# A mixture-of-experts layer on one core: experts in units of one, two or three, and slot lists made by TensorE from one-hot columns

**Trace summary.** One profiled execution on the slowest core, in us unless ns is written; L12 is line 12 of the kernel. 1 busy time (PEld: TensorE's weight loads), 2 busy tenths in 40 slices (PEclk: granted clock), 3 DMA queues, 4 the chain that ended last, 5 costly groups with the idle time before them and its releaser, 6 DMA issues.

```text
span 1108.1 us, 16999 instructions
## 1 busy us (share of the span) xinstructions
PE 947.8 (86%) x6853; PEld 497.1 (45%) x6853; DVE 350.9 (32%) x749; ACT 228.3 (21%) x475; POOL 167.9 (15%) x173
## 2 busy tenths in 40 slices
PE   4799999879998999999799797978798787978864
PEld 1464454458886854554333342323333232333322
DVE  1105486866455643552111111101111011101117
ACT  2212544323241412311111111111111011101102
POOL 0001005311160100017121110111101110111000
PEclk9898999999898999989899898989899898989888
DMA  9972550000313044516979999999999999999636
GB/s 373 392 299 76 190 195 1 0 2 4 123 49 118 4 166 199 231 49 262 390 296 420 424 424 420 421 415 382 423 357 417 360 424 370 390 391 373 268 141 276
DMA packets 49984, 291.35 MB, mean 263 GB/s; under 512 B 13616, under 2 KB 15680, under 8 KB 29280
## 3 DMA queue, kind: packets, MB, share of 16 engines
q1 hardware_dynamic: 38048, 270.72, 60.8%
q0 software_dynamic: 11856, 19.52, 4.8%
HBM read 287.64 MB, written 24.00 MB: 281 GB/s over the span
## 4 chain that ended last, share of the span: by engine, by line
PE 50%; DMA 35%; DVE 9%; issue 2%; POOL 1%; ACT 1%; SPq 1%; DVEq 0%; POOLq 0%; ACTq 0%
PE ps L1676 45%; DMA arena<-in_w 28%; PE ps L1679 5%; DMA arena<-expert_rows 2%; DMA arena<-in_w_in 2%; POOL slot_lists L703 1%; DMA arena<-in_w_ada 1%; DMA adarow<-h_scratch,arena 1%; DVE arena L1167 1%; DMA arena<-slot_lists 1%; DVE arena L1455 1%; DVE arena L1396 1%; DVE arena L426 1%; DVE arena L1433 0%; DVE arena L1257 0%
## 5 line engine op out<-in xcount | busy, mean ns | idle before, releaser
L1676 PE MATMUL ps<-arena 64*64 64x32 f32 (+9 forms) x5576 | 750.4, 375 | 100.7 <-DMA arena<-in_w 72.7
L1676 PEld LDWEIGHTS ps<-arena 64*64 64x64 f32 (+3 forms) x5576 | 356.7, 154 | 428.4 <-issue 360.9
L1499 DVE TENSOR_TENSOR arena<-arena,ps 128x256 f32<-128x256 f32 x41 | 17.2, 421 | 364.3 <-ACT arena L1025 364.3
L1679 PEld LDWEIGHTS ps<-const,arena 128*128 128x128 f32 x509 | 64.2, 173 | 54.2 <-issue 46.4
L1025 ACT ACTIVATE arena<-ps 128x256 f32<-128x256 f32 x41 | 15.7, 383 | 350.6 <-PE ps L1676 350.6
L1679 PE MATMUL ps<-const,arena 128*128 128x128 f32 x509 | 83.0, 294 | 2.9 <-DVE arena L1140 0.9
L688 POOL DMA_INDIRECT expert_rows<-arena x19 | 18.9, 997 | 238.1 <-DVE arena L1517 237.7
L688 POOL DMA_INDIRECT expert_rows<-modrow,arena x19 | 19.1, 1007 | 210.6 <-DVE modrow L1517 210.3
L1167 DVE SCALAR_TENSOR_TENSOR arena<-ps,col,arena 128x127 f32<-128x127 f32 (+1 forms) x60 | 24.9, 414 | 66.2 <-ACT arena L794 64.2
L1676 PE MATMUL ps<-arena,small 128*32 128x512 f32 x192 | 29.1, 698 | 14.6 <-DMA arena<-in_w_ada 14.5
L1676 PE MATMUL ps<-arena,const 128*128 128x384 f32 (+1 forms) x60 | 20.9, 498 | 16.2 <-DMA arena<-expert_rows 15.4
(11 more groups left out here) (230 smaller groups left out, 617.1 us busy)
## 6 DMA issues: line engine op xcount, KB each, us to landing
arena<-in_w SPq DMA_DIRECT2D x64, 2048.0 KB, 28.0
arena<-in_wd SPq DMA_DIRECT2D x64, 1024.0 KB, 29.0
arena<-in_w_ada SPq DMA_DIRECT2D x24, 1024.0 KB, 6.5
arena<-expert_rows SPq DMA_DIRECT2D x6, 1536.0 KB, 14.6
arena<-in_w_in SPq DMA_DIRECT2D x3, 2048.0 KB, 20.6
arena<-in_w_out SPq DMA_DIRECT2D x8, 512.0 KB, 5.3
arena<-mod_scratch SPq DMA_DIRECT2D x8, 512.0 KB, 7.7
arena<-in_w_in SPq DMA_DIRECT2D x1, 3072.0 KB, 23.0
```

The source lines that it names most:

```text
L1499: dve.tensor_tensor(hid[n % 2], sgl[n % 2], ps[:, 2 + n % 2, FF:2 * FF], ALU.mult).then_inc(sem("hid"), 1)
L1676: return pe.matmul(out, lhsT, rhs, start=start, stop=stop, skip_group_check=True)
L1679: return pe.transpose(out, in_, ident[0:n, 0:n])
```

**Starting point.**

| | before |
|---|---|
| median of 3 runs | 1102.24 us (1101.24 to 1110.58) |
| span of the profiled execution | 1108.1 us |
| PE busy | 947.8 us (86%) |
| DMA moved | 291.35 MB, mean 263 GB/s; packets under 512 B: 13616 |
| direct loads of the 2 MB pieces (`in_w`) | 64, issue to landing 28.0 us |
| direct loads of the 1 MB pieces (`in_wd`) | 64, issue to landing 29.0 us |
| chain that ended last | PE 50%, DMA 35%, DVE 9% |
| matmuls with weight tiles 128x32, an earlier stage (`arena,small 128*32`) | 192 records, mean 698 ns, 29.1 us busy |

**Task.**

```python
D_MODEL, N_EXPERTS, TOP_K, EXPERT_FF = 1024, 64, 6, 256     # 384 tokens

def moe(h, p):
    x2 = h.reshape(-1, h.shape[-1])
    scores = jax.nn.sigmoid((x2 @ p['router_w']).astype(f32))
...
    _, eidx = lax.top_k(jnp.where(emask > 0, biased, -jnp.inf), TOP_K)
    wsel = jnp.take_along_axis(scores, eidx, axis=-1)
    wsel = wsel / jnp.sum(wsel, axis=-1, keepdims=True) * ROUTED_SCALE
    gates = jnp.sum(jax.nn.one_hot(eidx, N_EXPERTS, dtype=f32) * wsel[..., None], axis=-2)

    def expert(acc, e):
        wg, wu, wd, ge = e
        y = (jax.nn.silu(x2 @ wg) * (x2 @ wu)) @ wd
        return acc + ge[:, None] * y, None

    routed, _ = lax.scan(expert, jnp.zeros_like(x2), (p['expert_wg'], p['expert_wu'], p['expert_wd'], gates.T))
    shared = (jax.nn.silu(x2 @ p['shared_wg']) * (x2 @ p['shared_wu'])) @ p['shared_wd']
    return (routed + shared).reshape(h.shape)
```

**Patch.** The 64 ranked experts are now 12 with 128 rows, 32 with 64 rows and 20 with 32 rows. Ten units hold three experts (64 + 32 + 32 rows), eleven hold two, twelve hold one: 33 units, in the order triple, pair, single. A triple's matmuls are written as four column groups of 32 rows, where the 64-row expert takes two. The lists come no longer by way of DRAM: TensorE transposes positions and gates, orders their columns by load, and for each unit multiplies one-hot slot columns (VectorE) by token numbers and gates; VectorE writes the result into the list, some units ahead of its gather. The 18 indirect transfers remain only in a branch for experts with more tokens than rows.

```diff
-N_STATIC, N_SINGLE = 4, 12
-N_PAIR = (E_N - N_SINGLE) // 2
-N_UNIT = N_SINGLE + N_PAIR
+N_STATIC, N_SINGLE, N_MID, N_SMALL = 4, 12, 32, 20
+N_TRIPLE = N_SMALL // 2
+N_PAIR = (N_MID - N_TRIPLE) // 2
+N_UNIT = N_SINGLE + N_TRIPLE + N_PAIR
...
 def unit_order():
...
+    while any(kinds.values()):
+        for kind in "TPS":
+            if kinds[kind]:
+                plan.append(kinds[kind].pop(0))
...
+def new_lists(n):
+
+    if n in (2, 3):
+        return (N_STATIC + 2 * (n - 2), N_STATIC + 2 * (n - 2) + 1)
+    m = STEPS[n][1] + 7
+    return (m,) if n > S_LAST and m < N_UNIT else ()
...
             def gather(n):
                 if n >= 4:
                     pool.wait_ge(sem("xt2"), n - 3)
+                if n >= N_STATIC:
+                    pool.wait_ge(sem("slist"), n - N_STATIC + 3)
...
-            pool.wait_ge(sem("d_list"), 16)
-            for k in range(TT * TOP_K):
-                pool.indirect_dma_start(out=list_d, out_offset=bass.IndirectOffsetOnAxis(ap=desti[:, k:k + 1], axis=0),
-                                        in_=rec[:, k, :], in_offset=None, bounds_check=N_LIST - 1,
-                                        oob_is_err=False).then_inc(sem("d_list"), 16)
             scatter(0)
-            pool.wait_ge(sem("d_list"), 16 * (TT * TOP_K + 1))
-            pool.dma_start(lists, list_d[0:OVER].rearrange("(p u) w -> p u w", p=P)).then_inc(sem("d_list"), 16)
-            pool.wait_ge(sem("d_list"), 16 * (TT * TOP_K + 2))
...
-            for t in range(TT):
-                own(dve.tensor_tensor(sel[:, t], rep(q[:, t, :], TOP_K), wide(kplace[:, t, :], E_N), ALU.is_equal))
-                by_choice(t, posx)
-                own(dve.tensor_reduce(dest[:, t, :], oht, AX.X, ALU.add))
-                by_choice(t, gate)
-                own(dve.tensor_reduce(gk[:, t, :], oht, AX.X, ALU.add))
...
+            def slots_of(m):
+
+                n = m - N_STATIC
+                if n >= 2:
+                    dve.wait_ge(sem("made"), n - 1)
+                at = UNITS[m][1]
+                for j, (o, w) in zip(at, slots(at)):
+                    ins = dve.tensor_tensor(oh[m % 2][:, :, o:o + w], rep(iota1[:, 0:w], TT), wide(p1_at[:, :, j], w),
+                                            ALU.is_equal)
+                ins.then_inc(sem("oneh"), 1)
+
+            def list_of(m, last):
+
+                dve.wait_ge(sem("made"), last - N_STATIC + 1)
+                at = UNITS[m][1]
+                for i, (o, w) in enumerate(slots(at)):
+                    c = MADE + 12 * (m % 4) + 3 * i
+                    dve.tensor_scalar(lists[o:o + w, m, 0:2], ps[o:o + w, 7, c:c + 2], NONE, None, ALU.add)
+                    ins = dve.tensor_copy(lists[o:o + w, m, 2:3].bitcast(F32), ps[o:o + w, 7, c + 2:c + 3])
+                ins.then_inc(sem("slist"), 1)
...
+            def parts_of(at):
+
+                if len(at) == 2:
+                    return [(i, slice(64 * i, 64 * i + 64)) for i in range(2)]
+                return [(i, slice(32 * g, 32 * g + 32)) for g, i in enumerate((0, 0, 1, 2))]
...
+                if n == 3:
+                    pe.wait_ge(sem("rank"), 11)
...
                 for c in range(KC):
-                    for i in range(2):
-                        r = slice(64 * i, 64 * i + 64)
+                    for i, r in parts_of(at):
                         ins = mm(ps[r, 2 + n % 2, :], xgT[m % 2][:, c, r], s13(at[i] % NSLOT)[:, c, :],
                                  c == 0, c == KC - 1)
...
+            def experts_t():
+
+                pe.wait_ge(sem("rank"), 7)
+                for t in range(TT):
+                    tr(ps[:, 7, t * P:(t + 1) * P], pq[:, t].rearrange("p a e -> p (a e)"))
+                tr(ps[:, 7, 384:512], gate[:, 0:2, :].rearrange("p t e -> p (t e)"))
...
+            def by_load():
+
+                pe.wait_ge(sem("rank"), 9)
+                for t in range(TT):
+                    for par in range(2):
+                        mm(ps[:, (7, 3)[par], 64 * t:64 * t + 64],
+                           by_expert[halves[par], t * P:(t + 1) * P], place[halves[par], :])
...
+            def made(m, told):
+
+                pe.wait_ge(sem("oneh"), m + 1)
+                pe.wait_ge(sem("slist"), 2 + told - N_STATIC)
+                at = UNITS[m][1]
+                c = MADE + 12 * (m % 4)
+                for t in range(TT):
+                    ins = mm(ps[:, 7, c:c + 3 * len(at)], oh[m % 2][:, t, :],
+                             vals_at[:, t, at[0]:at[-1] + 1, :].rearrange("p r w -> p (r w)"), t == 0, t == TT - 1)
+                ins.then_inc(sem("made"), 1)
...
             for n in range(2, N_STEP):
                 kind, m = STEPS[n]
                 up_step(n)
+                if n == 2:
+                    experts_t()
                 if kind == "E" and m + 1 < N_UNIT:
                     tokens_t(m + 1)
+                begun = new_lists(n - 1) if n > 2 else ()
+                for u in begun:
+                    made(u, begun[0])
                 down_step(n - 1)
+                if n == 2:
+                    by_load()
                 hid_step(n)
```

More of the change, by code:

```diff
@@ L32 @@
 BIG = 1 << 20
-N_STATIC, N_SINGLE = 4, 12
-N_PAIR = (E_N - N_SINGLE) // 2
-N_UNIT = N_SINGLE + N_PAIR
-OVER = P * N_UNIT
-N_LIST = OVER + T * E_N
+N_STATIC, N_SINGLE, N_MID, N_SMALL = 4, 12, 32, 20
+N_TRIPLE = N_SMALL // 2
+N_PAIR = (N_MID - N_TRIPLE) // 2
+N_UNIT = N_SINGLE + N_TRIPLE + N_PAIR
+N_LIST = T * E_N
+NONE, MADE = 4096.0, 448
 NSLOT = 5
 def unit_order():
-    plan = [(r,) for r in range(N_STATIC)]
[L49 to L57, removed]
+    mid, small = N_SINGLE, N_SINGLE + N_MID
+    second = mid + N_TRIPLE + N_PAIR
+    kinds = {"S": [(r,) for r in range(N_STATIC, N_SINGLE)],
+             "T": [(mid + t, small + t, small + N_TRIPLE + t) for t in range(N_TRIPLE)],
+             "P": [(mid + N_TRIPLE + k, second + k) for k in range(N_PAIR)]}
+    plan = [(r,) for r in range(N_STATIC)]
+    while any(kinds.values()):
+        for kind in "TPS":
+            if kinds[kind]:
+                plan.append(kinds[kind].pop(0))
     out, at = [], 0
     for ranks in plan:
-        out.append((ranks[0], ranks, tuple(range(at, at + len(ranks)))))
+        out.append((ranks, tuple(range(at, at + len(ranks)))))
         at += len(ranks)
@@ L65, with slots @@
 UNITS = unit_order()
-LOADS = [(n, r) for n, (_, ranks, _) in enumerate(UNITS) for r in ranks]
+LOADS = [(n, r) for n, (ranks, _) in enumerate(UNITS) for r in ranks]
+def slots(at):
+    return {1: ((0, 128),), 2: ((0, 64), (64, 64)), 3: ((0, 64), (64, 32), (96, 32))}[len(at)]
 STEPS = [("S", 0), ("S", 1), ("E", 0), ("S", 2)] + [("E", m) for m in range(1, N_UNIT)]
@@ L380, in program @@
         eq = ar(41160, 96).rearrange("p (t g k) -> p t g k", t=TT, g=8)
-        q = te(41160)
-        posx, emask = te(41352), te(41544)
+        pq = ar(41160, 384).rearrange("p (t a e) -> p t a e", t=TT, a=2)
+        q = pq[:, :, 1, :]
+        emask = te(41544)
         dest = ar(41736, 18).rearrange("p (t k) -> p t k", t=TT)
@@ L387, in program @@
         ix = ar(41844, 4).bitcast(I32)
-        sel = ar(41872, 1152).rearrange("p (t k e) -> p t k e", t=TT, k=TOP_K)
+        by_expert = ar(41872, 640)
+        oh = [a.rearrange("p (t s) -> p t s", t=TT) for a in (ar(41872, 3 * P), const[:, 576:960])]
+        vals_at = ar(42512, 576).rearrange("p (t r w) -> p t r w", t=TT, r=E_N)
+        p1_at = const[:, 128:320].rearrange("p (t r) -> p t r", t=TT)
+        sel = ar(6144, 1152).rearrange("p (t k e) -> p t k e", t=TT, k=TOP_K)
+        oht = ar(7296, 384).rearrange("p (k e) -> p k e", k=TOP_K)
+        posx = te(7680)
         onehot = [ar(41872 + P * i, P) for i in range(9)] + [ar(39600 + P * i, P) for i in range(3)]
@@ L400, in rk @@
             return early[0:parts, 3072 + at:3072 + at + n]
[L402 to L406, removed]
+        ranks_c = rk(0, 130)
+        keyr, keyc, ahead = rk(130, E_N, E_N), rk(194, 1, E_N), rk(196, E_N, E_N)
+        cap, capsm, rcol, place = rk(260, E_N), rk(324, E_N), rk(388, 1), rk(390, E_N)
+        expert_at = rk(454, E_N, 1).bitcast(I32)
+        pdif = rk(518, 192).rearrange("p (t e) -> p t e", t=TT)
         vals = rk(840, 48).rearrange("p (t s w) -> p t s w", t=TT, s=N_STATIC)
@@ L417, in unit_list @@
         def unit_list(m):
-            return slist[:, m, :] if m < N_STATIC else lists[:, UNITS[m][0], :]
+            return slist[:, m, :] if m < N_STATIC else lists[:, m, :]
         win = A["w_in"].rearrange("(p c) n -> p c n", c=KC)
@@ L565, in _ @@
                 sp.dma_start(Gf[:, s, :], mod_d[s, 5 * D:6 * D].partition_broadcast(P)).then_inc(sem("d_mb"), 16)
[L567 removed]
+            sp.wait_ge(sem("route"), 5)
             flag = sp.value_load(flagi[0:1, 0:1], min_val=0, max_val=1)
@@ L713, in _ @@
                 scatter(n)
-            pool.wait_ge(sem("route"), 7)
+            pool.wait_ge(sem("route"), 5)
             flag = pool.value_load(flagi[0:1, 0:1], min_val=0, max_val=1)
```

(109 more changed lines are left out.)

29 lines of the change are left out of this document (6 added, 23 removed).

**After the run.** Faster: a run takes 0.82% less time than it did.

| | before | after |
|---|---|---|
| median | 1108.73 us (6 runs, 1101.24 to 1110.86) | 1097.76 us (6 runs, 1092.97 to 1101.51) |
| ratio to before | | 0.9918, 95% interval 0.9894 to 0.9943 |
| span of the profiled execution | 1108.1 us | 1094.8 us |
| PE busy | 947.8 us | 907.2 us |
| PE idle for weights, `arena<-in_w`, 500 to 1050 us | 72.7 us in 21 waits | 107.6 us in 19 waits |

The account below looks back on a forecast made before the run. TensorE's order of steps was taken to bound the experts' stage until about 600 us, then the ring of weights. The sum was 1102 - 4 (list) - 4 (ring) = 1094 us, range 1070 to 1122.

Parts of the forecast that it names:

- 4 us ahead of the ring: Before the ring: dropping the 7.30 us list wait, less some 3 us of new list work, frees slots about 4 us earlier.
- 4 us in the ring: In the weight ring: about 25 us is lost in DMA dips; a lighter PE recovers say 8, with 4 us counted.
- the price of the new list work: Ahead of the ring: ten transposes, nine small matmuls and a VectorE chain were said to give back some 3 us.
- a lighter TensorE: In the ring: removing five units' PE work lets some of the loss in DMA dips go, say 8 us.
- The feared side effect: In the ring: three-slot units widen dips, each six-expert round stalls 2 to 3 us longer, giving 1125 us; slower by over 1%: 0.30.
- the dips in the DMA rate: In the ring: falls such as 215 GB/s at 808 us, just after a landing, while the up step holds the slots.
- Four strips at once: A triple's up step: column groups run side by side, so it takes 7 to 7.5 us, like a pair's 7.09 us.

Follow-up runs that it names:

- the other order at the end: Changed kernel, same 33 units: seven rounds of triple, pair, single, then triple, pair, triple, pair, triple, single, pair, pair; ratio to before 0.9948.

**Why the forecast time was right and two of its steps were not.**

The main cause of the measured gain is the three-expert units (triples: 64 + 32 + 32 rows in one pass). With them the ring of weights, the stage in which five buffer slots are refilled through one queue, takes 11 us less (493.2 to 482.2 us, from the first shared unit's up step to the last one). With the old lists and the new units alone the kernel took 0.9881 of the time before (interval 0.9859 to 0.9902); with the new lists and the old units 0.9997 (0.9976 to 1.0018). The forecast of 1094 us, against 1097.76 measured, was 1102 less 4 us ahead of the ring and less 4 us in the ring. That it came so near is in part luck: nothing was saved ahead of the ring and 11 us in it, two misses that cancel, and the time before, of six executions, is 1108.73 us where the sum began at 1102. The gain of 0.8% lies within 1%, an outcome that was given 0.28, less than the 0.42 for a gain of over 1%.

**Ahead of the ring: a saving of 4 us was forecast, none came.** The 7.30 us wait for the list by way of DRAM did go. The step that failed is the price of the new list work, put at some 3 us. Before and after, the distance from one up step of TensorE (PE) to the next, from the first fixed expert on, is by the starts of PE's rows:

| from, to | before, us | after, us |
|---|---|---|
| first fixed expert, to the last third of the shared expert | 12.23 | 15.75 |
| to the second fixed expert | 10.63 | 13.64 |
| to the third | 11.42 | 12.76 |
| to the fourth | 11.42 | 12.08 |
| to the first shared unit | 20.77 | 12.17 |

The first four grew by 8.5 us: transposes and matmuls of 0.7 to 1.3 us in each step, a wait of 1.99 us for VectorE, and the up step behind that wait (a window from 500 to 520 us has a granted clock of 0.91, part of it at the lower level of 1.2 GHz; before it is 1.00). The last one shrank by 8.6 us. All six kernels with lists made on the chip have this stretch at 66.4 us. Before it was 66.47 us, and in three other kernels with lists by way of DRAM, where the wait for the list was 5.0 to 7.2 us, 63.7 to 66.3 us, so the new lists may even have cost a little. A transfer's wait was turned into engine work of the same length on the engine that sets the pace there.

**In the ring: 4 us were forecast, from a lighter TensorE; 11 us came, and most of it not from that.** The step that failed is the cause. With matmuls put back into the triples, 52 us more of PE's busy time, the kernel still took 0.9911 of the time before (0.9893 to 0.9929), and its ring 485.1 us, 2.9 us more than without them. With transposes and matmuls of the old units left out, 27 us less of PE's busy time, the ring was 491.5 us, 1.7 us less than before. So the work of the five passes that PE is spared is worth up to 3 us of the 11. What PE gained turned into waiting: its idle time for the 2 MB pieces rose from 72.7 to 107.6 us.

**The feared side effect did not come.** The forecast expected triples to keep most of the dips in the DMA rate, as only two loads would be outstanding during a triple's up step, and named wider dips as the way to a slower kernel: a triple waits for three of five slots and frees none until its up step ends. One round of each kernel shows a narrower dip instead, and 424 GB/s during the triple's up step. Windows of before, from the landing that starts a pair's up step at 801.95 us on, then of after, from the landing that starts a triple's at 802.80 us:

```profile
801.95:807.95 6.00, 6.00 (x16) 2.00 (x18) 0.00 (x0) 0.00 (x0) 0.00 (x0) 0.52 0.97 406
807.95:813.95 6.00, 6.00 (x34) 2.58 (x32) 1.11 (x2) 0.98 (x2) 0.00 (x0) 1.00 0.59 227
813.95:863.79 49.84, 38.93 (x166) 16.80 (x163) 6.34 (x10) 6.78 (x14) 8.04 (x8) 0.99 1.00 409
```

```profile
802.80:810.80 8.00, 8.00 (x64) 2.38 (x64) 0.00 (x0) 0.00 (x0) 0.00 (x0) 0.82 1.01 424
810.80:814.80 4.00, 4.00 (x27) 2.62 (x20) 1.11 (x2) 0.98 (x2) 0.00 (x0) 1.00 0.74 252
814.80:854.81 40.01, 28.65 (x134) 12.48 (x133) 7.36 (x25) 4.84 (x10) 6.19 (x6) 0.90 0.99 408
```

Against the 424 GB/s of its best stretches the pair's dip loses 6 x (1 - 227/424) = 2.8 us, the triple's 4 x (1 - 252/424) = 1.6 us. One reason is in the queue, in the timeline of SyncE's issues right after the two up steps, before and after:

```profile
812.07 0.33 SPq L525 DMA_DIRECT2D arena<-in_w  x1
816.76 0.33 SPq L531 DMA_DIRECT2D arena<-in_wd  x1
```

```profile
811.49 0.33 SPq L546 DMA_DIRECT2D arena<-in_w  x1
812.58 0.43 SPq L552 DMA_DIRECT2D arena<-in_wd  x1
813.77 0.33 SPq L546 DMA_DIRECT2D arena<-in_w  x1
```

After the pair the queue puts out one 2 MB load, and the 1 MB behind it belongs to a slot of the pair ahead, whose down step ends 4.7 us later. After the triple, which a single precedes, the 1 MB and the next 2 MB are free to go. With the queue behind the first load made to wait for the down step as well, the changed kernel took 0.995 of the time before (0.9931 to 0.9969) and its ring 2 us more, so this is worth 2 us of the 11. With only the second and third slot held back it took 0.9912 (0.9885 to 0.9939), so filling three slots at once is not what counts.

**Where the 11 us show: the parts of a load land closer together.** The 2 MB of the last load were issued 531.5 us after the first fixed expert's up step in both kernels, and landed 11 us apart. Start and length of that load, before and after:

```profile
1019.63 28.02 DMA arena<-in_w
```

```profile
1017.48 16.98 DMA arena<-in_w
```

A load lands in 16 parts: its semaphore goes up 16 times, the kernel waits for all 16, and the trace has the time of each. Half of the parts of this load had landed 10.7 us after the issue in both kernels; the last came after 28.0 us before and after 17.0 us in the changed kernel. While the kernel before waits for the rest, most of the DMA engines are idle. Four microseconds shortly ahead of that landing, before and then after:

```profile
1040.00:1044.00 4.00, 2.96 (x9) 1.34 (x7) 0.78 (x2) 0.96 (x2) 0.00 (x0) 1.00 0.23 94
```

```profile
1028.00:1032.00 4.00, 2.15 (x18) 0.58 (x10) 0.75 (x1) 0.96 (x2) 0.67 (x1) 1.00 0.85 320
```

It is so all along the ring. For the loads issued from 600 to 1010 us the median time from the first part's landing to the last's is 20.2 us before and 11.2 us after. It is 19.9 to 20.4 us in three other kernels with the old units and 15.6 us in the one with the 1 MB loads moved back by one; it is 9.7 to 12.0 us in all six with triples. The bytes hardly come faster: from 100 to 255 of the 270.7 MB that the weights' queue moves it took 424.0 us before and 422.6 us after. (The changed kernel enters the ring 1.7 MB behind, at 81.8 in place of 83.5 MB, and has caught up 16 us later.) PE waits for the last part of a load, so the changed kernel can go on earlier with the same bytes moved.

**What stays open.** Why the parts land closer together with triples was not varied. It is not the lists (19.9 us with the new lists and the old units), and not PE's lighter work (9.7 us with the matmuls put back). Holding the queue back behind a triple's up step did not bring the 20 us back either (10.5 us), so the 2 us that this cost are another thing. Five passes fewer also mean five gathers and scatters fewer, of the same rows in all: their packets took 44.2 us before and 42.4 us after in the ring, as a mean over the 16 DMA engines, which is too little by itself for 11 us; whether they spread the parts was not tested. By the traces it is not the order of the last units.

**Four strips at once: held.** A triple's up step was forecast at 7 to 7.5 us and took 7.08 us, as long as a pair's (7.09) or a single's (7.03): four strips of 32 columns run side by side at no cost. The Trainium skill, "TensorE: Matmul & The Clock Gate", Part 3 on packing small matmuls, says that such tiles run concurrently in the array and gives a measured speedup of 2.38 times for three column tiles. This trace agrees, and has four at once in the 7.08 us, for float32 with 512 columns.

**What to carry to other kernels.**

In a stage that is bound by a ring of weight buffers, look at when the last part of a load lands and not at the rate alone: here the same bytes came at nearly the same pace, and the waits ended earlier as the parts landed 11 and not 20 us apart. Count too what the queue may issue without waiting right after a buffer is freed (2 us here). A lighter engine beside such a ring mostly gains idle time, here 35 us more of it. When a transfer's wait is replaced by work of the engine that sets the pace, price every insert by its rows, and the wait between engines and the lower clock behind it too: here 8.5 us for a saving of 8.6 us. And a run that comes out at the expected time still has to be read in the trace: moving the 1 MB loads back by one in the queue of the kernel before gave 0.9921 of its time, as expected of a shorter ring, but the ring was no shorter and most of the time was won ahead of it.

**What the runs showed of the hardware that was not expected.**

The 16 parts of one load of weights landed 20 us apart, as a median over the ring, in four kernels with units of one and two experts, and 10 to 12 us apart in six kernels with units of three, with nearly the same bytes moved in the same time (155 MB in 424.0 us before and in 422.6 us after).

Moving the 1 MB loads back by one in the weights' queue shortened a wait in quite another chain: PE's wait for the first shared unit's rows, behind the list read back from DRAM and the gather, fell from 7.30 us to 2.46 us in the profiled runs. The same wait was 7.23, 5.57 and 4.98 us in three other kernels whose lists went by way of DRAM, so it moves by itself by 2 us or so.

The part of the program ahead of the experts, the same code in all of them, ended up to 5.8 us apart in the traces of kernels that share everything up to the first triple (the first fixed expert's up step at 485.97 us after, at 491.76 us with the other order at the end). Differences of 3 us between kernels are therefore read here from stretches inside a trace, and not from spans.
